# Dilated queries copied by GpSimd into the order of their dilation

### Which function is being tuned?

```python
DILATED_PATTERNS = ((128, 1), (512, 4), (2048, 16))
def dilated_branch(q, k, v, rel_bias, window, dilation):
    w = window // dilation
    span = w * dilation
    ...
    def split(t):
        ...
        t = t.reshape(B, H, L, dilation, Dh).transpose(0, 1, 3, 2, 4)
        return t.reshape(B, H, dilation, nb, w, Dh)
    ...
    qs = split(q)
    kk = with_prev(split(k))
    vv = with_prev(split(v))
    s = jnp.einsum('bhrnqd,bhrnkd->bhrnqk', qs, kk).astype(jnp.float32) * (Dh ** -0.5)
    ...
    e = jnp.exp(s - m)
    l = jnp.sum(e, axis=-1, keepdims=True)
    o = jnp.einsum('bhrnqk,bhrnkd->bhrnqd', (e / l).astype(v.dtype), vv)
```

### What does the change do?

GpSimd copies a group's queries from `DQT` into `DQ16`, in the order of residues modulo 16, and for the groups from the second on also into `DQ4`, in the order of residues modulo 4. `DQ4` is the space of one buffer of the forgetting attention's selected queries, which is free after the seventh streamed slot. TensorE waits for the copies ahead of a group's fifth and ninth unit. The keys are read as before.

```diff
@@ -196,6 +196,8 @@
         WC8 = [ar.alloc(32, F32).rearrange("p (h t) -> p h t", t=4) for _ in range(2)]
         RW = [ar.alloc(32, F32).rearrange("p (h t) -> p h t", t=4) for _ in range(2)]
         RCF = ar.alloc(8, F32)
+        DQ16 = ar.alloc(CH, BF16)
+        DQ4 = QS[0]
         QX0 = QX[0].rearrange("p h n -> p (h n)").bitcast(F32)
         AG = QX0[:, 0:OC]
         DF = [QX0[:, OC * (i + 1):OC * (i + 2)] for i in range(2)]
@@ -282,6 +284,7 @@
         d_ag, d_df, v_fin, t_to, v_to = sem("d_ag"), [sem(f"d_df{i}") for i in range(2)], sem("v_fin"), sem("t_to"), sem("v_to")
         d_r = [sem(f"d_r{i}") for i in range(8)]
         g_wb = sem("g_wb")
+        p_q16, p_q4 = sem("p_q16"), sem("p_q4")
         d_dk, d_vd, v_b, v_acc, a_ld, a_rd, v_otd = (sem("d_dk"), sem("d_vd"), sem("v_b"), sem("v_acc"), sem("a_ld"),
                                                      sem("a_rd"), sem("v_otd"))
 
@@ -840,6 +843,10 @@
                 m, i = d // NDIL, d % NDIL
                 if i == 0:
                     e.wait_ge(d_dk, 32 * (m + 1))
+                if i == 4 and m >= 1:
+                    e.wait_ge(p_q4, m)
+                if i == 8:
+                    e.wait_ge(p_q16, m + 1)
                 dd = dil_d(i)
                 for hh in range(2):
                     rows = slice(64 * hh, 64 * hh + 64)
@@ -852,6 +859,9 @@
                         KV = K.rearrange("p (t n r) -> p t r n", t=6, r=4)
                         QV = Q.rearrange("p (t n r) -> p t r n", t=2, r=4)
                         qa, qb, qm = QV[:, 0, i - 4, :], QV[:, 1, i - 4, :], QV[:, :, i - 4, :]
+                        if m >= 1:
+                            c0 = 256 * (i - 4)
+                            qa, qb, qm = DQ4[rows, c0:c0 + 128], DQ4[rows, c0 + 128:c0 + 256], DQ4[rows, c0:c0 + 256]
                         kp, km, kc = KV[:, 3, i - 4, :], KV[:, 4, i - 4, :], KV[:, 5, i - 4, :]
                     else:
                         break
@@ -865,7 +875,7 @@
                             for hh in range(2):
                                 rows = slice(64 * hh, 64 * hh + 64)
                                 KV = DKT[rows, :].rearrange("p (n r) -> p r n", r=16)
-                                QV = DQT[rows, :].rearrange("p (n r) -> p r n", r=16)
+                                QV = DQ16[rows, :].rearrange("p (r n) -> p r n", r=16)
                                 c0 = 512 * hh + 128 * j + 64 * part
                                 mm = e.matmul(S_ps[u % 2][:, c0:c0 + 64], KV[:, r, 64 * part:64 * part + 128], QV[:, r, :],
                                               start=True, stop=True)
@@ -1741,12 +1751,25 @@
                 e.indirect_dma_start(out=AG, out_offset=None, in_=CAP_s,
                                      in_offset=bass.IndirectOffsetOnAxis(ap=GIDX[:, g:g + 1], axis=0)).then_inc(d_ag, 16)
 
+            def sorted_queries(m):
+                e.wait_ge(d_dk, 32 * (m + 1))
+                if m >= 1:
+                    e.wait_ge(t_qk, max(d_at[NDIL * m - 1] + 1, slot_end[8]))
+                    e.tensor_copy(out=DQ4.rearrange("p (r t n) -> p r t n", r=4, t=2),
+                                  in_=DQT.rearrange("p (t n r) -> p r t n", t=2, r=4)).then_inc(p_q4, 1)
+                e.tensor_copy(out=DQ16.rearrange("p (r n) -> p r n", r=16),
+                              in_=DQT.rearrange("p (n r) -> p r n", r=16)).then_inc(p_q16, 1)
+
+            sorted_at = {slot_start[2]: 0, slot_start[9] + 2: 1}
+            sorted_at.update({dil_end[m - 1] + 4: m for m in range(2, 8)})
             load(0)
             squares(0)
             load(1)
             load(2)
             wait_own(e)
             for u in range(NU):
+                if u in sorted_at:
+                    sorted_queries(sorted_at[u])
                 for k, b, i in items_at.get(u - 1, ()):
                     if k == "St" and b + 1 < NB:
                         squares(b + 1)
```

### What did one profiled run look like?

How to read it: one execution, slowest core, us unless ns; L and a number is a source line. 1 busy time by engine, 2 the same in 40 slices (tenths; PEclk the granted TensorE clock), 3 DMA queues, 4 the chain that set the end, 5 groups by cost and what they waited for, 6 DMA issues and landing times.

```text
span 2598.3 us, 57137 instructions; the slowest of 8 cores (2565.9 to 2598.3 us)
## 1 busy us (share of the span) xinstructions
PE 2282.5 (88%) x20500; PEld 1163.0 (45%) x20500; DVE 1104.6 (43%) x1543; ACT 1585.7 (61%) x2149; POOL 388.4 (15%) x252
## 2 busy tenths in 40 slices
PE   3999998999999998988889889889759979989896
PEld 1444444555555554554545445445424334334342
DVE  3323431334344345454454554544643443533512
ACT  2321127688888886776867768677776436545411
POOL 3341101221221221112111221110000000000000
PEclk9889989999999998998999989899979989989998
DMA  9862241143345542644413214212213343343453
GB/s 205 185 116 41 62 114 38 46 91 71 72 84 92 96 91 56 124 101 67 94 22 93 69 22 96 41 39 93 87 66 94 106 162 98 107 161 103 138 157 117
DMA packets 180509, 241.62 MB, mean 93 GB/s; under 512 B 47632, under 2 KB 127888, under 8 KB 179344
## 3 DMA queue, kind: packets, MB, share of 16 engines
q1 hardware_dynamic: 107088, 155.62, 19.1%
q0 software_dynamic: 47808, 76.06, 18.0%
q10 hardware_dynamic: 25344, 6.29, 1.1%
HBM read 261.22 MB, written 63.73 MB: 125 GB/s over the span
## 4 chain that ended last, share of the span: by engine, by line
PE 70%; issue 10%; DVE 9%; ACT 8%; DMA 2%; SPq 1%; DVEq 0%; POOL 0%; ACTq 0%; POOLq 0%
PE psall L895 9%; PE psall L994 8%; PE psall L1082 7%; PE psall L1074 7%; PE psall L784 7%; PE psall L1873 5%; PE psall L1848 5%; PE psall L791 5%; PE psall L1859 4%; ACT arena L1187 4%; PE psall L900 2%; PE psall L870 1%; DVE arena L1538 1%; DVE arena L2032 1%; PE psall L1788 1%
## 5 line engine op out<-in xcount | busy, mean ns | idle before, releaser
L1187 ACT ACTIVATE arena<-psall 128x1024 bf16<-128x1024 f32 x960 | 940.6, 1023 | 273.4 <-PE psall L895 269.0
L994 PEld LDWEIGHTS psall<-arena 128*128 128x128 bf16 x8256 | 370.0, 99 | 192.5 <-issue 46.4
L895 PE MATMUL psall<-arena 64*128 64x512 bf16 (+3 forms) x2112 | 381.5, 389 | 53.6 <-ACT arena L1187 38.4
L994 PE MATMUL psall<-arena 128*128 128x65 bf16 x8256 | 407.0, 196 | 10.4 <-issue 4.2
L1074 PE MATMUL psall<-arena 128*128 128x512 bf16 x960 | 291.4, 393 | 36.6 <-DVE arena L1529 26.2
L1082 PE MATMUL psall<-arena 128*128 128x512 bf16 x960 | 286.8, 393 | 6.2 <-DVE arena L1538 5.7
L1724 POOL TENSOR_TENSOR arena<-arena 128x4096 bf16<-128x4096 bf16 x30 | 210.3, 7011 | 215.9 <-PE psall L1009 179.2
L784 PE MATMUL psall<-arena 128*128 128x512 bf16 (+1 forms) x800 | 193.4, 406 | 30.5 <-ACT arena L1108 30.5
L1848 PE MATMUL psall<-arena 128*128 128x512 bf16 x704 | 176.2, 396 | 27.9 <-DMA arena<-Wg_b 15.8
L895 PEld LDWEIGHTS psall<-arena 64*128 64x128 bf16 x2112 | 100.7, 93 | 205.4 <-issue 176.1
L1123 ACT ACTIVATE arena<-psall,arena 128x512 bf16<-128x512 f32 x64 | 43.9, 686 | 231.1 <-PE psall L791 231.1
(11 more groups left out here) (202 smaller groups left out, 2677.5 us busy)
## 6 DMA issues: line engine op xcount, KB each, us to landing
arena<-xT POOLq DMA_DIRECT2D x42, 1024.0 KB, 10.7
arena<-Wg_b SPq DMA_DIRECT2D x88, 256.0 KB, 2.6
arena<-Wu_b SPq DMA_DIRECT2D x88, 256.0 KB, 2.6
arena<-Wd_b SPq DMA_DIRECT2D x176, 128.0 KB, 2.2
CAP_s<-arena SPq DMA_DIRECT2D x56, 260.0 KB, 3.2
arena<-w SPq DMA_DIRECT2D x4, 2048.0 KB, 13.4
arena<-DV_s SPq DMA_DIRECT2D x16, 512.0 KB, 6.8
arena<-x_own SPq DMA_DIRECT2D x16, 512.0 KB, 6.9
```

Source lines behind the costliest of these rows:

```text
L895: mm = e.matmul(S_ps[u % 2][:, 512 * hh + c0:512 * (hh + 1)], KX[s % 2][rows, hp, 128 * kt:128 * (kt + 1)], q, start=True, stop=(s >= 2))
L994: mm = e.matmul(O_ps[:, 512 * hh + 65 * t:512 * hh + 65 * (t + 1)], PT[n % 4][:, 512 * hh + 128 * t:512 * hh + 128 * (t + 1)], VX[s % 2][: ...
L1187: e.activation(out=PT[n % 4], in_=S_ps[u % 2], func=AF.Exp).then_inc(a_exp, 1)
```

### How long did it take before?

| what | us |
|---|---|
| median of 3 runs | 2597.12 (2586.31 to 2704.92) |
| the profiled execution's own time | 2599.82 |
| its span (core 6, the slowest) | 2598.3 |
| spans of the eight cores | 2565.9 to 2598.3 |
| TensorE busy | 2282.5 (88%) |
| ScalarE busy | 1585.7 (61%) |
| VectorE busy | 1104.6 (43%) |
| GpSimd busy | 388.4 (15%) |
| TensorE's share of the chain that ended last | 70% |
| 960 to 1790 us (the dilated units): TensorE / ScalarE / VectorE / GpSimd busy | 726.35 / 618.50 / 433.60 / 148.35 of 830.00 |
| mean granted TensorE clock in that stretch | 0.93 of full speed |

### Did it help?

| | before | after |
|---|---|---|
| median of 9 runs each, us | 2595.71 | 2571.77 |
| the profiled execution's own time / its span | 2599.82 / 2598.3 | 2571.77 / 2570.0 |
| TensorE busy | 2282.5 | 2235.6 |
| ScalarE / VectorE / GpSimd busy | 1585.7 / 1104.6 / 388.4 | 1583.7 / 1111.2 / 413.8 |
| first dilated score matmul to last dilation-16 one, median of 8 cores | 788.7 (785.1 to 801.9) | 775.4 (768.5 to 786.0) |

The account below looks back on a forecast made before the run. TensorE mostly sets the pace in the dilated stretch (726 of 830 us busy, ScalarE 619). Dilation 4 saves 7.7 us, dilation 16 saves 2, slowed VectorE returns 1 or 2: net 8 less, 2,589 us, range 2,572 to 2,604.

Parts of the forecast that it names:

- TensorE time saved there counts at nearly its own length: In the stretch of the dilated units, TensorE mostly sets the pace, so its saved time shortens the run nearly one for one.
- The weight loads keep their stride and hold most of the dilation-16 pace, so 2 us: Dilation-16 score matmuls: strided key loads, 145 ns against 146 a pair, hold most of the pace; a quarter of 8.8 us gained.
- the values' 28.5 ns a matmul: Pace of the values' 64-column matmuls, 14.6 us / 512; claimed out of reach for dilation-16 scores without contiguous keys.
- 0.54 ns a column as the price of the stride, at most 8.8 us for dilation 16: Strided queries, priced from 256-column matmuls (267 against 405 ns): 7.7 us for dilation 4, 8.8 for dilation 16 if all exposed.
- The copies are cheap and ahead of their use: 15 GpSimd copies, 30 to 55 us on an engine 15% busy, tens of units early except the second group's; waits rare.
- Slowed VectorE work returns 1 or 2 us: VectorE work slowed with GpSimd's added copies may give back 1 or 2 us of the gain.
- The feared way to slower: GpSimd stalls at queries' transfer or copies, squares come late, TensorE waits 4 us at 15 copies: 60 us; slower chance 0.04.

### Why was the prediction right in direction and short in size?

The prediction was 8 us less, 2,589, with a range from 2,572 to 2,604 and 94% for a change within 2%. The measured ratio of 0.9934 (0.9916 to 0.9953) is 17 us less and within 2%. From the 2,597 that the forecast started at, that ratio gives 2,580, inside the range; the median itself, 2571.77 us, lies 0.2 us below its lower end. The main cause of the gain is that TensorE no longer reads the dilation-16 queries with a stride: the 512 matmuls that do it went from 37.6 to 21.1 us of busy time, and with that copy alone the kernel already took 11 us less (0.9959, 0.9945 to 0.9974).

Below, "the stretch" is the time from a core's first to its last dilated score matmul (median of eight cores: 788.7 us before, 775.4 after), and "a pair" is two dilation-16 matmuls, one for each head of a head pair. In these terms the outcome is 22.4 us of busy time saved, less 5.0 us that went with new waits and 4.1 us for the copies: 13.3 us. The forecast had 9.7 us saved, less 1 or 2. It came as near as it did partly by luck, as two misses pull against each other: with the right 16.5 us for dilation 16 in place of 2, its own working would have given 22 or 23 us, too much.

- **TensorE time saved there counts at nearly its own length: only in part.** 22.4 us of busy time in the score matmuls gave 13.3 us of the stretch, 59%. With the copies and their waits left out, it was 17.4 us. The 5.0 us that were missing even so go with new waits, and TensorE's waits in the stretch rose from 95.7 to 99.7 us at the median of the cores without the copies (102.7 with them): the scores finish sooner, and TensorE meets the exponentials and biased scores that it used to reach late. Waits for a dilated unit's exponential rose from 0.4 to 0.9 us on each core to 4.6 to 5.6, and were 5.4 to 6.7 when no copies were made. On one core those for biased scores rose from 1.3 to 3.5 (3.7 without copies).
- **The weight loads keep their stride and hold most of the dilation-16 pace, so 2 us: the step that failed.** The load's 145 ns and the pair's 146 ns agreed, and the agreement was taken for cause. With the keys made contiguous and the queries left strided, loads fell to 113 ns and the matmuls stayed at 35.3 us busy, the stretch within 0.3 us of before. The term of 2 us, a quarter of what the strided queries could cost, measured 16.5. The loads do matter, but second: the pace was nearly that of the slower of two streams, 147 ns a pair with strided queries and 82 with strided keys alone, and only behind the first does the second show in full. With both contiguous it is 50 ns and 12.9 us. That the values' 28.5 ns a matmul was out of reach without contiguous keys held: 41 ns with strided keys, 25 with contiguous ones.
- **0.54 ns a column as the price of the stride, at most 8.8 us for dilation 16: right for dilation 4, wrong for 16.** Dilation 4 lost 5.9 us, against 7.7 predicted. But its queries lie 8 bytes apart, two to a 16-byte line, and those of dilation 16 lie 32 bytes apart. With dilation 16 reading at 8, 16 and 32 bytes, the matmuls were busy 22.2, 36.7 and 37.7 us. The figures fit a price per 16-byte line (an estimate): 147 ns a pair for 64 lines is 2.3 ns each. The shortest contiguous matmuls took 267 ns for 256 columns and 188 for 64, so a contiguous column costs 79 / 192 = 0.41 ns and 256 of them 105 ns; with 138 more that is 243 ns for 128 lines, 1.9 ns each. The 1.9 rests on durations whose ends are modelled; the three busy times do not need it. The 22.2 us at 8 bytes only bound the price, as the loads' 82 ns a pair lies above it.
- **The copies are cheap and ahead of their use: right.** 25.4 us more GpSimd busy time, under the 30 to 55 expected (1.1 us a copy for dilation 4, 2.05 for 16), and no wait of TensorE names a copy on any core.
- **Slowed VectorE work returns 1 or 2 us: somewhat more.** Without the copies the stretch was 4.1 us shorter at the median; the intervals of the two kernels' ratios overlap, so the size rests on the stretch. It is uneven: 5.3, 15.8 and 7.3 us on three cores, -0.9 to 5.2 on the other five. On those three alone a VectorE operation of 0.69 us that began under a copy took 2.35, and on one of them TensorE waited 1.76 us for what came after it.
- **The feared way to slower**, GpSimd's squares held up behind its waits and copies, did not come: GpSimd waited 59.3 us for transfers on one core, and no wait of TensorE names GpSimd on any. The price written for it, 60 us more and 2,655 us, is off by 2: 2,597 and 60 are 2,657.

The Trainium skill, page Advanced Engine Details and Errata, section SBUF Cachelines, gives 16-byte lines, full performance with at least two hits on a line, and a penalty when each access goes to another line. The jump between 8 and 16 bytes agrees with the first and the last. The second agrees for the 64-column matmul (22.2 us busy at 8 bytes, 21.1 contiguous), but there the loads hide the price; the 256-column matmul with two hits on each line took 405 against 267 ns, so here the measurement decides: two hits a line did not make it free.

### What carries over to other kernels?

When two streams feed a matmul, a load whose length equals the spacing doesn't show that the load sets it: take the stride from one at a time. Judge a strided bf16 moving operand by how many 16-byte lines it touches as well as by its column count, and fix the moving operand first where both are strided, since the other's gain (8.2 us of busy time here) shows only after it; on its own it was 2.4. And a copy on an idle GpSimd was nearly free here until it fell beside VectorE operations with two SBUF inputs; look for it core by core, as it may hit some cores and not others.

### What did the runs show of the hardware that was not expected?

- With strided weights, moving 64 columns 16 or 32 bytes apart takes 143 to 147 ns for a pair of matmuls (one for each head), 8 bytes apart 87, contiguous 82: of the three distances the first is cheap and the other two cost nearly the same.
- The weight load's recorded length depends on the matmuls beside it: with the same strided keys it was 145 ns at the median beside strided queries and 161 beside contiguous ones, while its group's busy time fell from 31.5 to 20.2 us (core 5). Lengths of loads that overlap are no measure of their pace.
- A GpSimd copy and a VectorE operation with two SBUF inputs wait for each other, and the later one pays. A copy that began 0.13 us after a VectorE operation of 1.27 us took 3.04 us instead of 2.05; VectorE operations of 0.69 and 0.19 us that began under a copy took 2.35 and 1.74 us and ended 0.55 and 0.06 us after it. All 36 VectorE operations with both inputs in SBUF that began under a copy took more than 1.15 times their usual length, and none of 56 with an input in PSUM.
